# The last level of a block inverse: 64x64 products in two column groups of the array

## The edit

The four products of each set go to two column groups: units 0 and 1 write partitions 0 to 63 of the bank, units 2 and 3 partitions 64 to 127, each pair side by side in 128 columns. The products are issued in the order 0, 2, 1, 3. Each copy of 64 partitions and 256 elements becomes two of 64 partitions and 128 elements; the second one of each pair reads the upper partitions and writes the lower ones.

```diff
-            sc.activation(p6[0:64, :, :], blocks(D0[0:64, 0:256], 4), ACT.Copy).then_inc(E("p6"), 1)
+            for s in range(2):
+                last = sc.activation(p6[0:64, 2 * s:2 * s + 2, :], blocks(D0[64 * s:64 * s + 64, 0:P], 2), ACT.Copy)
+            last.then_inc(E("p6"), 1)
             diagonal((0, 32))
             tail_next()
             split(9)
             act.wait_ge(E("xt6"), n)
-            sc.activation(ym[0:64, 0:4, 64:P], blocks(D1[0:64, 0:256], 4), ACT.Copy).then_inc(E("y6"), 1)
+            for s in range(2):
+                last = sc.activation(ym[0:64, 2 * s:2 * s + 2, 64:P], blocks(D1[64 * s:64 * s + 64, 0:P], 2), ACT.Copy)
+            last.then_inc(E("y6"), 1)
...
-            for u in range(4):
-                last = one(D0[0:64, 64 * u:64 * u + 64], lmat[64:P, u, 0:64], ym[64:P, u, 64:P])
+            for u in (0, 2, 1, 3):
+                r, c = 64 * (u // 2), 64 * (u % 2)
+                last = one(D0[r:r + 64, c:c + 64], lmat[64:P, u, 0:64], ym[64:P, u, 64:P])
             last.then_inc(E("lp6"), 1)
             fill(1)
...
-            for u in range(4):
-                last = one(D1[0:64, 64 * u:64 * u + 64], xm[0:64, u, :], p6[0:64, u, :])
+            for u in (0, 2, 1, 3):
+                r, c = 64 * (u // 2), 64 * (u % 2)
+                last = one(D1[r:r + 64, c:c + 64], xm[0:64, u, :], p6[0:64, u, :])
             last.then_inc(E("xt6"), 1)
             fill(1)
```

## The program it belongs to

```python
lmat = jnp.einsum('nbhcd,nbhed->nbhce', kb, k) * decay_strict
eye = jnp.eye(c, dtype=jnp.float32)
tmat = lax.linalg.triangular_solve(lmat + eye, jnp.broadcast_to(eye, lmat.shape),
                                   left_side=True, lower=True, unit_diagonal=True)
u_base = jnp.einsum('nbhce,nbhef->nbhcf', tmat, v * beta[..., None])
w_dec = jnp.einsum('nbhce,nbhed->nbhcd', tmat, kb * jnp.exp(gc)[..., None])
```

## Where the time went without the edit

| | |
|---|---|
| time, median of 3 runs | 2062.27 us (2061.71 to 2063.69) |
| span of the profiled execution | 2061.9 us |
| PE busy | 2039.8 us (99%) |
| DVE busy | 1253.5 us (61%) |
| ACT busy | 939.3 us (46%) |
| chain that ended last | PE 93%, DVE 5%, issue 1%, ACT 0% |
| L786 ACT p6 copy, 16 times | 379 ns each (median) |
| L791 ACT ym copy, 16 times | 360 ns each (median) |
| PE weight loads waiting for the ym copy of L791 | 2.8 us, 15 times |

### One profiled run, no edit

The page is one execution under the profiler, slowest core; times in us unless marked ns, Lnnn a source line. Parts: engine busy times, 40 slices in busy tenths (PEclk is TensorE's granted clock), DMA queues, the critical chain, the costliest instruction groups (busy, mean ns, idle before and its releaser), DMA issues.

```text
span 2061.9 us, 51677 instructions
## 1 busy us (share of the span) xinstructions
PE 2039.8 (99%) x19467; PEld 1959.5 (95%) x19467; DVE 1253.5 (61%) x2238; ACT 939.3 (46%) x2005; POOL 156.5 (8%) x354
## 2 busy tenths in 40 slices
PE   8999999999999999999999999999999999999998
PEld 7999999999999999999899999999999999999998
DVE  5766677776667776667754445555556556744433
ACT  5555555564555555455543334333333333433343
POOL 4101011010011101101100010000000000000010
PEclk9999999999999999999999999999999999999999
DMA  6544555554555554455555445454544445444443
GB/s 203 166 133 136 162 153 153 152 144 122 144 162 156 150 148 137 125 163 152 159 166 162 134 152 171 147 160 144 161 157 141 150 154 161 157 155 143 150 138 110
DMA packets 380491, 311.13 MB, mean 151 GB/s; under 512 B 19945, under 2 KB 377018, under 8 KB 379834
## 3 DMA queue, kind: packets, MB, share of 16 engines
q1 hardware_dynamic: 378554, 306.30, 49.0%
q10 hardware_dynamic: 1872, 3.96, 0.6%
HBM read 283.85 MB, written 27.25 MB: 151 GB/s over the span
## 4 chain that ended last, share of the span: by engine, by line
PE 93%; DVE 5%; issue 1%; ACT 0%; DVEq 0%; POOL 0%; ACTq 0%; POOLq 0%
PE ps L297 28%; PE ps L298 26%; PE ps L299 26%; PE ps L1227 10%; DVE s_s L1164 2%; PE ps L1382 2%; DVE wlo L288 1%; DVE silu L1019 1%; DVE silu L1017 1%; DVE amat L1174 1%; PE ps L1353 0%; DVE xlo L896 0%; PE ps L1356 0%; DVE sq L903 0%; PE ps L2030 0%
## 5 line engine op out<-in xcount | busy, mean ns | idle before, releaser
L297 PE MATMUL ps<-xhi,whi 128*128 128x320 f32 x3072 | 983.8, 320 | 5.8 <-DVE wlo L288 2.6
L299 PE MATMUL ps<-xhi,wlo 128*128 128x320 f32 x3072 | 949.6, 309 | 0.0
L298 PE MATMUL ps<-xlo,whi 128*128 128x320 f32 x3072 | 949.4, 309 | 0.0
L288 DVE TENSOR_TENSOR wlo<-wraw,whi 128x1024 fp32r<-128x1024 f32 (+1 forms) x484 | 579.1, 1217 | 240.2 <-ACT whi L283 237.7
L283 ACT ACTIVATE whi<-wraw 128x1024 fp32r<-128x1024 f32 (+1 forms) x484 | 498.0, 1050 | 307.8 <-PE ps L299 276.7
L297 PEld LDWEIGHTS ps<-xhi,whi 128*128 128x128 f32 x3072 | 577.4, 188 | 30.5 <-issue 15.9
L298 PEld LDWEIGHTS ps<-xlo,whi 128*128 128x128 f32 x3072 | 577.9, 188 | 0.9
L299 PEld LDWEIGHTS ps<-xhi,wlo 128*128 128x128 f32 x3072 | 577.3, 188 | 0.0
L297 PE MATMUL ps<-bhi,whi 128*128 128x320 f32 x512 | 157.7, 308 | 0.0
L298 PE MATMUL ps<-blo,whi 128*128 128x320 f32 x512 | 157.6, 308 | 0.0
L299 PE MATMUL ps<-bhi,wlo 128*128 128x320 f32 x512 | 157.6, 308 | 0.0
(11 more groups left out here) (352 smaller groups left out, 2048.1 us busy)
## 6 DMA issues: line engine op xcount, KB each, us to landing
wraw<-in_delta_w_in_dram SPq DMA_DIRECT2D x384, 256.0 KB, 3.0
wraw<-in_pool_w_in_dram SPq DMA_DIRECT2D x256, 256.0 KB, 3.0
wraw<-in_delta_w_out_dram SPq DMA_DIRECT2D x128, 256.0 KB, 3.3
wraw<-in_pool_w_out_dram SPq DMA_DIRECT2D x128, 256.0 KB, 3.3
s_s<-in_state_delta_dram SPq DMA_DIRECT2D x32, 512.0 KB, 6.2
out_dram<-s_s SPq DMA_DIRECT2D x32, 512.0 KB, 4.2
wraw<-in_pool_w_group_dram SPq DMA_DIRECT2D x64, 256.0 KB, 3.2
dec<-gc_rows SPq DMA_DIRECT2D x16, 320.0 KB, 4.0
```

Of the source, the lines that this page charges most:

```text
L288: nc.vector.tensor_tensor(wlo[:, slot, 0:width], wraw[:, slot, 0:width], whi[:, slot, 0:width].bitcast(F32), ALU.subtract).then_inc(E("w_l ...
L297: mm(o, whi[:, slot, w], hi[:, k_x, :], start=first, stop=False)
L298: mm(o, whi[:, slot, w], lo[:, k_x, :], start=False, stop=False)
L299: done = mm(o, wlo[:, slot, w], hi[:, k_x, :], start=False, stop=last)
```

## Forecast, written ahead of the run

TensorE, busy 99%, was taken as the bound; per round the first set's 0.23 us against 0.2 to 0.36 us of longer copies, over 15 rounds likeliest +1.2 us, gave 2063.5 us, range 2060 to 2067 us.

## Timing with the edit

Run time stayed within half a per cent, up by 0.14%.

| | before | after |
|---|---|---|
| time, median of 20 runs | 2063.89 us (2061.54 to 2064.50) | 2066.36 us (2065.17 to 2067.13) |
| span of the profiled execution | 2061.9 us | 2064.7 us |
| PE busy | 2039.8 us | 2033.8 us |
| ACT busy | 939.3 us | 946.2 us |

The ratio is 1.0014 (after to before), with a 95% interval of 1.0008 to 1.0020: the change makes the kernel slower by 1.7 to 4.1 us (2063.9 x 0.0008 and x 0.0020). The profiled execution after took 2066.37 us, 1.7 us more than its span. TensorE is busy 6 us less, and yet the kernel takes longer.

What follows compares the result with a forecast made beforehand.

Steps and rivals of the forecast that it cites:

- The path: After the second set TensorE waits 0.18 us for ScalarE's copy into ym, which waits for ScalarE's own work.
- the sum: Per delta-loop round, first set's saving against both longer copies: -0.03 to +0.13 us, over 15 rounds no change to +2 us.
- The products in two column groups: In each set of 64x64 products on TensorE, four starts of 58 ns go: about 0.23 us, 0.46 us a round.
- Only the first set's saving: Of TensorE's gain only the first set's 0.23 us a round counts, as p6 can start earlier.
- The cost of the pairs of copies: On ScalarE, two copies for one, to p6 and into ym, add 0.2 to 0.36 us a round together.
- The lower bound: By start distances, each ScalarE pair, to p6 and into ym, costs perhaps only 0.1 us more.
- The upper bound: A 32x128 pair took 0.55 us against single copies' 0.38 and 0.36 us: up to 0.17 and 0.19 us more.

## Afterwards

### Why the prediction was right, and where its sum was off

The prediction was +1.2 us, within 0.2%, and the kernel became 0.14% slower (interval 0.08 to 0.20%), 2066.36 us, near the upper end of the range of 2060 to 2067 us. The path was right; the price of the copies on it was put too low, and it was put down to their number, which is the smaller part of it. The forecast stood on 2062.27 us for the kernel before, from three runs, where 20 runs gave 2063.89 us: 1.6 of the 2.9 us between forecast and time come from that. A round lost 0.21 us where the sum allowed at most 0.13 us, 2 us in all; the range held because it was wider than the sum, and in that there is luck.

**The products in two column groups were sized rightly.** It was forecast that each set of 64x64 products gives about 0.23 us, from the spacing of the passes and from other products of this kernel that run in four column groups. The weight loads of a set took 0.31 us after and 0.54 us before. The Trainium skill, "TensorEngine Tiling (Array Packing)", section "Key Properties", says that tiles work independently and can load weights and multiply in parallel; the trace agrees.

**Only the first set's saving was to count, and that held.** The forecast was that TensorE waits for ScalarE's copy into ym, and that this copy waits for ScalarE's own work, not for the second set. The first set's end let ScalarE begin the copies to p6 0.22 us sooner. With the second set alone in two column groups the set was 0.23 us shorter and the wait behind it 0.40 us longer; the round grew from 60.76 to 60.87 us.

**The cost of the pairs of copies is the term that failed.** Two copies in place of one, to p6 and into ym, were put at 0.2 to 0.36 us a round together, and measured at 0.50 us: 0.18 us at p6, 0.20 us at ym, both at the forecast's upper bound, and 0.12 us that was in no term, because the ym copies no longer start ahead of the end of the weight split before them (ScalarE's copy that makes the high half of the next projection's weights). The lower bound, from start distances, would need a second copy that begins before the first has ended. These do not: each pair reads PSUM at partition 0 and then at 64, and the second copy starts 0.012 us behind the end of the first. The upper bound came from a pair of 32x128 copies elsewhere in the kernel before, taken as the price of a second copy. But that pair reads PSUM at partition 64 and then at 0, and its second copy, too, starts 0.012 us behind the end of the first in all 16 rounds. That its price fitted here so well was luck: a second copy from the same partitions costs 0.05 us.

**VectorE took back 0.10 us a round,** which was not in the sum either: before the change TensorE also waited a little later for ud, a tile that VectorE makes, and with everything 0.28 us later that wait is gone. That leaves 0.18 us. A round became 0.21 us longer, 3.1 us in 15 rounds; the other 0.03 us arises later in the round, and its cause stays open. With the copies split in two and the products as before, 0.02 us of the same is there.

**The main cause of the loss** is ScalarE's path in front of ym: its pairs of copies made that path 0.50 us longer in each round, and TensorE's first set gave back only 0.22 us. With the second copy of each pair left out (units 2 and 3 not copied) and as many products in the same two column groups as in the change, the kernel took 2058.27 us against 2063.30 us before, ratio 0.9975 (0.9965 to 0.9985). Of the 0.50 us, the second copies as such are 0.10 us: with two copies from the same partitions and the products as before, the path to the products that read ym grew from 3.35 to 3.45 us. The other 0.40 us are three reads of PSUM that start late because the partition changed: within the p6 pair, from p6 to ym, and within the ym pair. With the two copies into ym in the other order, so that the second of these changes does not occur, that path fell from 3.62 to 3.49 us and the round from 60.97 to 60.84 us. The same place was hit with only the first set in two column groups: the copy into ym, single as before, started 0.02 us behind the weight split and not 0.09 us ahead of its end. That the two within the pairs are of the same kind is argued from the trace of the copies in the same partitions, where all three are absent.

### What to carry to other kernels

Packing small products on TensorE pays only as far as the engine that moves their results is not what the next product waits for; here 0.46 us a round of TensorE time was bought with 0.50 us on the engine in the path. When results land in several partition groups, count what the copies lose between them as well as their lengths, and order the copies so that each reads from where the last one read; one such swap gave back 0.13 us a round here. A saving ahead of a wait counts only as far as it lets the engine that is waited for finish sooner: the second set's 0.23 us only made the wait behind it longer.

### What the hardware showed that was not expected

- In these traces ScalarE overlaps neighbouring instructions by about 0.095 us, but not when the read of PSUM moves to another start partition. In the kernel after, all 16 pairs of p6 copies and all 16 pairs into ym start their second copy about 0.012 us behind the end of the first; with the same shapes read from the same partitions, the pairs took 0.43 and 0.41 us instead of 0.56 us. The destination partitions were the same in both cases.
- The Trainium skill, "ScalarE: Activation LUTs", section "What ACT_TABLE_LOAD costs", says that back-to-back ACTIVATEs overlap by about 93 ns. The trace agrees where the partition stays (0.09 us between the weight split and the single copy into ym before the change) and shows no overlap where it moves (a gap of 0.012 us between the copies of a pair in the change).
- What counts is the last read of PSUM, not the last instruction. Between the p6 copies and the ym copies ScalarE ran five instructions that read SBUF, the weight split last. With only the first set in two column groups, the unchanged single copy into ym started 0.02 us behind that split, as the p6 copies had last read PSUM at partition 64; before the change it started 0.09 us ahead of the split's end.
- The same seems to hold for reads of SBUF: the two block-diagonal copies, at partitions 0 and 32, take 0.67 us as a pair with no overlap. There the destination moves as well. One place of the kernel before speaks for the read: the weight split behind the copy into p5 starts 0.024 us behind that copy's end in all 16 rounds, though both write at partition 0, and ScalarE's last read of SBUF was at partition 96; the split ahead of the ym copy, with the last read of SBUF at partition 0, starts 0.09 us early. No run changed this, so it is not shown.
